# Reordered tiles, sample tail and first norms, and weight loads with one descriptor per partition, in an eight-core decoder step

**Trace summary.** How to read it: one execution, slowest core, us unless ns; L and a number is a source line. 1 busy time by engine, 2 the same in 40 slices (tenths; PEclk the granted TensorE clock), 3 DMA queues, 4 the chain that set the end, 5 groups by cost and what they waited for, 6 DMA issues and landing times.

```text
span 892.8 us, 18892 instructions; the slowest of 8 cores (879.6 to 892.8 us)
## 1 busy us (share of the span) xinstructions
PE 781.7 (88%) x6659; PEld 536.4 (60%) x6659; DVE 391.5 (44%) x899; ACT 357.1 (40%) x884; POOL 160.4 (18%) x203
## 2 busy tenths in 40 slices
PE   3778779898898898898998858787999999999996
PEld 2656657686686686686686636566844444444443
DVE  1565545554654654655655532642412232322112
ACT  3365555566566566466646523432301010101101
POOL 3063333023023023023023310100000010100000
PEclk9898889999999999999999979899999999999999
DMA  9995986243343343341331299157144556535321
GB/s 162 174 199 82 166 158 125 61 109 71 62 108 69 64 108 69 65 107 49 72 96 50 54 178 172 48 125 133 43 162 146 208 196 229 197 145 177 124 88 48
DMA packets 65163, 104.96 MB, mean 118 GB/s; under 512 B 22816, under 2 KB 38112, under 8 KB 63280
## 3 DMA queue, kind: packets, MB, share of 16 engines
q1 hardware_dynamic: 51344, 77.32, 28.8%
q0 software_dynamic: 13440, 26.35, 20.9%
q10 hardware_dynamic: 288, 0.08, 0.1%
HBM read 93.38 MB, written 36.70 MB: 146 GB/s over the span
## 4 chain that ended last, share of the span: by engine, by line
PE 67%; DVE 10%; ACT 9%; issue 8%; DMA 5%; DVEq 1%; ACTq 0%; SPq 0%
PE B L617 26%; PE B L346 19%; PE B L458 7%; PE B L321 5%; PE B L332 4%; DMA aTd<-ast 3%; ACT rr L631 2%; ACT xn L631 2%; PE B L302 2%; DMA xt<-xp 1%; DMA aTs<-ast 1%; DVE mixh L949 1%; DVE Cf L949 1%; ACT numS L631 1%; ACT Dt L631 1%
## 5 line engine op out<-in xcount | busy, mean ns | idle before, releaser
L346 PE MATMUL B<-xn2T,wup 128*128 128x256 bf16 x2048 | 248.5, 279 | 13.8 <-ACT rr L631 13.1
L617 PE MATMUL B<-wdn,aTl 128*128 128x512 bf16 (+1 forms) x1088 | 236.5, 379 | 0.0
L346 PEld LDWEIGHTS B<-xn2T,wup 128*128 128x128 bf16 x2048 | 200.7, 100 | 47.8 <-issue 17.6
L617 PEld LDWEIGHTS B<-wdn,aTl 128*128 128x128 bf16 (+1 forms) x1088 | 106.5, 99 | 126.5 <-issue 0.4
L943 DVE TENSOR_TENSOR ast<-rr 128x512 bf16<-128x512 f32 x116 | 86.4, 749 | 165.7 <-ACT rr L631 144.5
L631 ACT ACTIVATE rr<-B 128x512 f32<-128x512 f32 x132 | 78.1, 595 | 155.9 <-PE B L346 141.3
L943 DVE TENSOR_TENSOR xt<-xt,B 128x512 f32<-128x512 f32 (+1 forms) x68 | 46.7, 687 | 208.4 <-PE B L617 149.7
L631 ACT ACTIVATE junk<-xt 128x1024 bf16<-128x1024 f32 (+1 forms) x17 | 18.0, 1057 | 214.5 <-DVE xt L943 214.5
L458 PE MATMUL B<-w_out_sb,mixT 128*128 128x512 bf16 (+1 forms) x272 | 66.6, 402 | 7.5 <-DVE mixT L943 7.5
L1364 POOL TENSOR_SCALAR_AFFINE_SELECT Dt<-Dt 128x512 f32<-128x512 f32 x16 | 10.3, 644 | 265.6 <-ACT Dt L631 242.0
L458 PEld LDWEIGHTS B<-w_out_sb,mixT 128*128 128x128 bf16 (+1 forms) x272 | 27.9, 104 | 43.5 <-issue 15.8
(11 more groups left out here) (219 smaller groups left out, 920.5 us busy)
## 6 DMA issues: line engine op xcount, KB each, us to landing
aTd<-ast SPq DMA_DIRECT2D x56, 256.0 KB, 3.0
aTl<-aTd SPq DMA_DIRECT2D x14, 1024.0 KB, 6.0
xt<-xp SPq DMA_DIRECT2D x16, 512.0 KB, 6.0
wup<-w_up POOLq DMA_DIRECT2D x8, 1024.0 KB, 21.2
wdn<-w_down POOLq DMA_DIRECT2D x8, 1024.0 KB, 19.3
yp<-xt SPq DMA_DIRECT2D x16, 512.0 KB, 4.7
x2d<-xt SPq DMA_DIRECT2D x14, 512.0 KB, 3.0
xt<-x2d SPq DMA_DIRECT2D x14, 512.0 KB, 6.8
```

Of the source, the lines that this page charges most:

```text
L346: ins = te.matmul(b[:, hf * 256:(hf + 1) * 256], lhsT=wup[f // 4][:, k, (f % 4) * 128:(f % 4 + 1) * 128], rhs=xn2T[g % 2][:, k, :], start= ...
L617: ins = te.matmul(b[0:rows_, :], lhsT=av[:, f, 0:rows_], rhs=wdn[f // 4][:, f % 4, half * 512:(half + 1) * 512], start=f == 0, stop=f == 31)
```

**Starting point.**

| what | value |
|---|---|
| profiled execution, its time | 893.85 us |
| its span (slowest core) | 892.8 us |
| spans of the eight cores | 879.6 to 892.8 us |
| PE, PEld busy | 88%, 60% |
| DVE, ACT, POOL busy | 44%, 40%, 18% |
| chain that ended last | PE 67%, DVE 10%, ACT 9%, issue 8%, DMA 5% |
| weight queue (q0) | 13440 packets, 26.35 MB, 20.9% of 16 engines |

**Task.**

```python
def block(x, pool_ctx, pos, run_mlstm, norm1, w_in, ...):
    u, q, k, v, o, ig, lf = mixer_inputs(x, norm1, w_in, b_gate)   # rmsnorm, one projection
    u_ext = jnp.concatenate([pool_ctx.astype(u.dtype), u], axis=1)
    pool_out = pool_mix(u_ext, pos, w_pool, pool_scale)            # window means - u, 4 small matmuls
    h, mstate = run_mlstm(q, k, v, ig, lf)                         # chunked, carries C, n, m
    x = x + mixer_output(pool_out, h, o, head_gain, w_out, x.dtype) # per-head rmsnorm * sigmoid(o), out projection
    x = x + channel_mixer(x, norm2, w_up, w_down)                  # rmsnorm, relu^2 MLP of 4096
    ...
```

**Patch.** The sample's slot is spread over tiles 12 and 13: its numerators and norm come in tile 12 (with a buffer of its own, `numX`, in the place of `C0b`), its head scaling at the end of tile 12, and its output projection in the middle of tile 13. The transposes of `x2` of tiles 0 and 1 and of `xn` of tiles 3 and 4 move into tiles 1 and 2 (`LATE_TR`). In the last two tiles `head_rstd` and `mix_heads` go ahead of a `fill`; VectorE drains `c0` ahead of a square; a few `fill` counts move. Weight loads are issued without the cut into pieces of 4096 bytes.

```diff
+LATE_TR = (1, 2)
...
+    elif _t == 2:
+        FILL[_t] = {'g': 0, 'u': 2, 'k': 1, 'mh': 0, 'out': 1, 'tr': 3, 'x2': 1}
...
+        FILL[_t] = {'g': 2, 'u': 2, 'k': 2, 'mh': 1, 'out': 0, 'tr': 3, 'x2': 2}
...
 # TensorE
             for t in range(NT):
                 n = t + 2
                 scores(t)
-                if n < NT:
+                if t in LATE_TR:
+                    xn_tr('xn', n, 128)
+                    numerators(t)
                     gates(n)
-                fill(t, 'g')
-                numerators(t)
+                else:
+                    if n < NT:
+                        gates(n)
+                    fill(t, 'g')
+                    numerators(t)
                 if n < NT:
                     fm('u', n)
-                fill(t, 'u')
+                if t == S_SLOT:
+                    mixh_tr(SAMP)
+                    pool_mm(SAMP)
+                if t in LATE_TR:
+                    xn_tr('x2', t - 1, 128)
+                else:
+                    fill(t, 'u')
...
                 state(t)
+                if t in LATE_TR:
+                    fill(t, 'u')
+                if t == S_SLOT - 1:
+                    sample_num()
+                if n < NT and t + 1 >= EARLY:
+                    fm('q', n)
+                if t == S_SLOT:
+                    out_proj(SAMP)
...
+                if t == S_SLOT - 1:
+                    sample_turn()
...
 # ScalarE
                 fill(t, 'g')
+                if t in LATE_TR:
+                    norm2(t - 1)
                 if n < NT:
                     softplus(n)
...
+                if n >= NT:
+                    head_rstd(t, 128, colW[t % 2])
...
-                norm2(t)
+                if t + 1 not in LATE_TR:
+                    norm2(t)
...
 # VectorE
                 head_scale(t)
-                fill(t, 'u')
+                if t == S_SLOT:
+                    pool_mix(SAMP)
+                if n >= NT:
+                    mix_heads(t)
+                if t not in LATE_TR:
+                    fill(t, 'u')
...
                 if n < NT:
                     k_evict(n)
-                fill(t, 'k')
                 if t in C0_SLOTS:
...
                     a_drained(ve.tensor_copy(out=numC[:, :, 8 * e:8 * e + 8], ...), 'c0', e)
+                fill(t, 'k')
                 pool_mix(t)
...
 # GpSimd
             def weights(t, src, sem):
-                ge.dma_start(out=t, in_=src, max_dma_last_dim=4096).then_inc(S(sem), 16)
+                ge.dma_start(out=t, in_=src).then_inc(S(sem), 16)
```

More of the change, by code:

```diff
@@ L32 @@
 S_SLOT = 13
+LATE_TR = (1, 2)
 for _t in range(NT):
     _n = _t + 2
-    A_SEQ += [(_w, _n) for _w in 'guqkv' if _n < NT]
+    _in = _n < NT
+    _s = _t == S_SLOT
+    A_SEQ += ([('g', _n), ('u', _n)] if _in else []) + ([('pool', SAMP)] if _s else []) + ([('q', _n)] if _in else [])
+    A_SEQ += ([('out0', SAMP), ('out1', SAMP)] if _s else []) + ([('k', _n), ('v', _n)] if _in else [])
     A_SEQ += [('c0', _t - 3)] if _t in C0_SLOTS else []
-    A_SEQ += [('pool', _t)] + ([('o', _n)] if _n < NT else []) + [('out0', _t), ('out1', _t)]
+    A_SEQ += [('pool', _t)] + ([('o', _n)] if _in else []) + [('out0', _t), ('out1', _t)]
     M_SEQ += [(_w, _t) for _w in ('qk', 'n01', 'n23')] + ([('cl', _t + 1), ('rb', _t + 1)] if _t + 1 < EARLY else [])
[L39 to L46, removed]
+    M_SEQ += [(_w, _t) for _w in ('c01', 'c23')] + ([('nv', SAMP), ('nt', SAMP)] if _t == S_SLOT - 1 else [])
+    T0_SEQ += [('xn', _n), ('x2', _t - 1)] if _t in LATE_TR else []
+    T0_SEQ += [('xn', _t + 3)] if _t + 1 not in LATE_TR and _t + 3 < NT else []
+    T0_SEQ += [('x2', SAMP)] if _s else []
+    T0_SEQ += [('x2', _t)] if _t + 1 not in LATE_TR else []
+    T1_SEQ += [('kT', _t)] + ([('mh', SAMP)] if _s else []) + [('mh', _t)]
 NA = {k: n for n, k in enumerate(A_SEQ)}
@@ L85 @@
         FILL[_t] = {'g': 1, 'u': 1, 'k': 1, 'mh': 0, 'out': 1, 'tr': 1, 'x2': 1}
+    elif _t < NT - 1:
+        FILL[_t] = {'g': 3, 'u': 3, 'k': 2, 'mh': 1, 'out': 0, 'tr': 2, 'x2': 1}
     else:
-        FILL[_t] = {'g': 3, 'u': 3, 'k': 2, 'mh': 1, 'out': 0, 'tr': 2, 'x2': 1}
+        FILL[_t] = {'g': 2, 'u': 2, 'k': 2, 'mh': 1, 'out': 0, 'tr': 3, 'x2': 2}
 M_FIRST = {}
@@ L125, in ssq_of @@
 def ssq_of(t):
-    return 15 if t == SAMP else t + 1 + (t > S_SLOT)
+    return S_SLOT + 1 if t == SAMP else t + 1 + (t >= S_SLOT)
 def build_nc():
@@ L206, in build_nc @@
         numC = sb("numC", [128, 4, 64]); Zs = sb("Zs", [128, 4, 64], BF16); ogs = sb("ogs", [64, 512])
-        colS = sb("colS", [80, 12]); colSw = sb("colSw", [64, 20]); C0b = sb("C0b", [128, 8, 128], BF16)
+        colS = sb("colS", [80, 12]); colSw = sb("colSw", [64, 20]); C0b = sb("C0b", [128, 8, 128], BF16); numX = sb("numX", [64, 4, 128], at=off["C0b"])
         xn2Ts = sb("xn2Ts", [128, 8, 64], BF16)
@@ L272, in before @@
         def before(t):
-            return S_SLOT if t == SAMP else SAMP if t == S_SLOT + 1 else t - 1
+            return S_SLOT - 1 if t == SAMP else SAMP if t == S_SLOT else t - 1
         def width(t):
@@ L530, in pe_program, with sample_num, sample_turn @@
             xn_tr('xn', 2, 128)
+            def sample_num():
+                free_m('nv', SAMP)
+                c = NM[('qk', SAMP)]
+                te.wait_ge(S('m%d_drained' % (c % 2)), c // 2 + 1)
+                for h in range(4):
+                    ins = te.matmul(m_bank('nv', SAMP)[:, h * 64:(h + 1) * 64], lhsT=vtS[0:64, h, 0:128], rhs=PtS[:, h, :])
+                filled_m(ins, 'nv', SAMP)
+            def sample_turn():
+                free_m('nt', SAMP)
+                c = NM[('nv', SAMP)]
+                te.wait_ge(S('m%d_drained' % (c % 2)), c // 2 + 1)
+                for h in range(4):
+                    ins = te.transpose(out=m_bank('nt', SAMP)[0:64, h * 128:(h + 1) * 128], in_=numC[:, h, :], identity=ident_f[:])
+                filled_m(ins, 'nt', SAMP)
             for t in range(NT):
@@ L546, in pe_program @@
                 state(t)
-                if t == S_SLOT + 1:
-                    xn_tr('x2', SAMP, 64)
+                if t in LATE_TR:
[6 more added lines that the diff above has]
+                    out_proj(SAMP)
                 if n < NT:
-                    if t + 1 >= EARLY:
-                        fm('q', n)
                     fm('k', n)
                     tm('v', n)
+                if t == S_SLOT - 1:
+                    sample_turn()
                 if t in C0_SLOTS:
@@ L563, in pe_program @@
                 fill(t, 'out')
-                if t + 3 < NT:
+                if t + 1 not in LATE_TR and t + 3 < NT:
                     xn_tr('xn', t + 3, 128)
                 if t == S_SLOT:
[L567 to L579, removed]
+                    xn_tr('x2', SAMP, 64)
                 fill(t, 'tr')
-                xn_tr('x2', t, 128)
+                if t + 1 not in LATE_TR:
+                    xn_tr('x2', t, 128)
                 fill(t, 'x2')
[L583 to L586, removed]
             for m in range(M_SEAM, U_ALL):
@@ L770, in num_evict @@
                     se.wait_ge(S('mixh_ready'), t)
-                if t == S_SLOT + 1:
-                    se.wait_ge(S('samp'), SD['mh3'])
                 for w, h0 in (('n01', 0), ('n23', 2)):
@@ L775, in num_evict, with squares @@
                     m_drained(A(numS[:, h0:h0 + 2, :], m_bank(w, t)[:, 0:258].rearrange("p (h t) -> p h t", h=2), AF.Copy), w, t)
-            def squares(t, n, W):
+            def squares(t, n, W, num):
                 c = NM[('nt', SAMP) if t == SAMP else ('n23', t)]
@@ L780, in squares @@
                 for h in range(4):
-                    ins = A(hj[0:n, h, :], numS[0:n, h, 0:128], AF.Square, accum_out=W[0:n, 4 + h:5 + h])
+                    ins = A(hj[0:n, h, :], num[0:n, h, 0:128], AF.Square, accum_out=W[0:n, 4 + h:5 + h])
                 ins.then_inc(S('ssq'), 1)
@@ L865, in act_program @@
                 fill(t, 'g')
+                if t in LATE_TR:
+                    norm2(t - 1)
                 if n < NT:
                     softplus(n)
-                if t == S_SLOT + 1:
-                    norm2(SAMP)
                 num_evict(t)
-                squares(t, 128, colW[t % 2])
+                squares(t, 128, colW[t % 2], numS)
+                if n >= NT:
+                    head_rstd(t, 128, colW[t % 2])
                 if n < NT:
                     u_evict(n)
+                if t == S_SLOT:
+                    mixt(SAMP)
+                if t not in LATE_TR:
+                    fill(t, 'u')
+                if n < NT:
                     gate_exps(n)
-                head_rstd(t, 128, colW[t % 2])
-                fill(t, 'u')
+                    head_rstd(t, 128, colW[t % 2])
                 if t + 1 < EARLY:
@@ L886, in act_program @@
                     decays(t + 1)
+                if t == S_SLOT - 1:
+                    m_filled('nt', SAMP)
+                    c = NA[('c0', 7)]
```

(55 more changed lines are left out.)

**Forecast.** The prediction took TensorE, busy for 88% of the span, to bound the kernel. Gains of 10 + 2.5 + 3 + 3 + 1 = 19.5 us, less 2 us charged for the weight loads, left 876.5 us, range 865 to 890.

**After the run.** Change in run time: +0.88%.

The changed kernel takes 901.68 us (median of 4 runs, 901.09 to 901.82) against 894.06 us: the ratio is 1.0088, with a 95% interval of 1.0064 to 1.0113. It is 7.6 us slower, where 17.6 us faster was forecast. The profiled execution took 901.09 us, its spans 890.7 to 900.0 us. In some executions the cores of one die run at a lower clock and the time is some per cent longer; all medians in this document leave these out.

What follows compares the result with a forecast made beforehand.

Steps and rivals of the forecast that it cites:

- the one from the gaps of TensorE to the sum: Whole kernel: TensorE's gaps and low clock counted as gain, 10 + 2.5 + 3 + 3 + 1 = 19.5 us.
- TensorE's waits for the scaled heads `mixh` and for the sample's `numC`: Sample tail and last two tiles: of waits of 10.5 and 2.9 us, 10 and 2.5 us counted as gone.
- The low clock behind the gaps: Sample's output projection, 6.19 us against 3.65 us for tile 14's: 3 us given back without the gaps.
- TensorE passing the first norms: Opening of tiles 1 and 2: TensorE passes waits for normalised rows; 3 of 6.8 us counted as gain.
- The `numC` wait in eight tiles: TensorE's 12.1 us wait in eight tiles mostly turns into one for `mixT`: 1 us gain.
- Weight loads as whole partitions: Weight loads: no gain on the path, input tiles and activation stores may land later; 2 us charged.
- The prediction's way to the other side: Larger descriptors: first input tiles 5 us later, VectorE stalled 20 us around tiles 13 to 15; about 900 us; slower 0.12.

**Why the prediction was wrong.**

The forecast was 876.5 us, 17.6 us less than the kernel before; measured were 901.68 against 894.06 us, 7.6 us more. The step that failed is the one from the gaps of TensorE to the sum: time gained ahead of a transfer that sets the end of the next stage was counted as time gained at the end.

That transfer, the load of five blocks of down weights that GpSimd issues in tile 13, is the main cause of the outcome. It fills the transfer engines (share 0.98 from 515 to 558 us). The results of the MLP groups must be stored through the same engines before their buffer is free, and these stores then land after 20.7 us (median) instead of 3, the median of the whole run. Before, the sample's slow tail lay over this stretch, which stores little, so most of the load was hidden behind its waits. The change takes the tail away, tile 14 with its twelve MLP groups starts 12.2 us earlier, and meets the load: it takes 57.4 us in place of 40.7. The load starts no earlier, since it waits for the projection of tile 15, which in tile 13 now comes behind the sample's output projection (issue at 514.65 us, 508.87 before).

With the load cut to an eighth tile 14 took 33.7 us and the changed kernel 880.52 us, 6.9 us less than the kernel before with the same cut (887.37 us); with the full load it was 7.6 us more. So the load turns a gain of 6.9 us into a loss of 7.6 us: some 14.5 of the 25.2 us between forecast and measurement (an estimate from these two differences). The rest lies in the other terms: without the load the change would still have brought 7 us and not 17.6.

Point by point:

- *TensorE's waits for the scaled heads `mixh` and for the sample's `numC`, 12.5 us, were counted as gone.* The waits for `mixh` went (10.5 us to none), and the sample's `numC` wait of 2.9 us became one of 2.7 us, for `Cf`, in tile 12. Tiles 11 to 13 gave 5.2 us, and with the load small in both kernels tiles 13 and 14 together are 11.2 us shorter in the changed one (70.7 against 81.9 us), while tile 12 is 5.4 us longer. The prediction placed the sample's scaling in tiles 13 and 14; the change has it in tiles 12 and 13, and tile 14 so runs its MLP groups right into the load. That is where this gain was lost.
- *The low clock behind the gaps, 3 us given back.* The sample's projection fell from 6.19 to 3.61 us, as forecast, but the low clock moved: the output projections of tiles 12 and 13 took 5.13 and 5.30 us, at a granted clock of 0.72 and 0.69, where before they took 3.61 us each at 1.00. So this term came to nothing; why the clock falls there is open. Behind the new waits of tile 14 it is low again, 0.77 from 515 to 558 us. The projection of tile 13, before and after:

```profile
507.38 3.61 PE L458 MATMUL B<-w_out_sb,mixT 128*128 128x512 bf16 x16 [1.99 <-DVE mixT L943]
```

```profile
510.68 5.30 PE L464 MATMUL B<-w_out_sb,mixT 128*128 128x512 bf16 x16 [1.99 <-DVE mixT L975]
```

- *TensorE passing the first norms, 3 us.* Tiles 0 and 1 gave 3.6 us and tile 2 took 4.9 us more, of which 1.2 us are two transposes that moved into it. In sum this was worth nothing: ScalarE and VectorE still do the same chain, and TensorE waits for its later links (6.7 us of waits in tile 2, 3.3 before).
- *The `numC` wait in eight tiles, which was to turn into one for `mixT`, 1 us.* This term was mis-sized: tiles 3 to 10 gave 11.8 us. The waits of 12.1 us for `numC` and 11.3 us for `kT` there became 13.0 us for `mixT`. The wait for `kT` stood in the trace of before and was not costed:

```profile
PE B L467 <- DVE kT L1079: 11.3, 8, 1.7
```

  It probably went by another part of the change: on ScalarE a ReLU now goes ahead of the gate's exponentials, which wait for VectorE.

```diff
 # ScalarE
                     u_evict(n)
+                if t == S_SLOT:
+                    mixt(SAMP)
+                if t not in LATE_TR:
+                    fill(t, 'u')
+                if n < NT:
                     gate_exps(n)
-                head_rstd(t, 128, colW[t % 2])
-                fill(t, 'u')
+                    head_rstd(t, 128, colW[t % 2])
```

ScalarE in one such tile, before (tile 6, scores at 257.68 us) and after (tile 8, scores at 322.55 us):

```profile
266.27 0.51 ACT L631 ACTIVATE rowsP<-rowsP 4x128 f32<-4x128 f32 x2 [1.77 <-DVE rowsP L949]
266.69 0.42 ACT L631 ACTIVATE colW<-colW 128x4 f32<-128x4 f32 x2
267.03 0.60 ACT L631 ACTIVATE rr<-B 128x512 f32<-128x512 f32 x1
```

```profile
329.89 0.60 ACT L655 ACTIVATE rr<-B 128x512 f32<-128x512 f32 x1 [0.51 <-PE B L352]
331.15 0.51 ACT L655 ACTIVATE rowsP<-rowsP 4x128 f32<-4x128 f32 x2 [0.66 <-DVE rowsP L981]
```

  The ReLU comes 9.35 us into the tile before, 7.34 us after, and VectorE's square, state and `kT` behind it move up. This is read from the traces and wasn't run alone.
- *Weight loads as whole partitions, 2 us against.* The direction was right, the size too small, and the place wrong. With the whole-partition descriptors alone the kernel took 903.68 us, 0.86% (0.58 to 1.13) more than before: 3.9 us at the start and 4.6 us in tile 15 and the last "up" groups. In tile 14, where the larger descriptors were feared most, they cost nothing: the tile took 39.2 us with them alone, and with the reordering 57.4 us with whole loads and 57.3 us with pieces. The reordering alone took 898.52 us, 0.27% (0.07 to 0.48) more than before, since its lead of 16.0 us at the start of tile 14 (mean of the cores) is given back in tile 14 (16.6 us) and behind it (6.3 us).

The start shows how the descriptors act. The first weight block and the input tiles, of the transfers issued in the first 30 us (KB each, median us to landing), before and after:

```profile
wk<-w_in POOLq DMA_DIRECT2D x1, 1024.0 KB, 15.7
xt<-xp SPq DMA_DIRECT2D x2, 512.0 KB, 12.3
```

```profile
wk<-w_in POOLq DMA_DIRECT2D x1, 1024.0 KB, 12.7
xt<-xp SPq DMA_DIRECT2D x2, 512.0 KB, 18.0
```

The first weight block lands 3.0 us earlier and the input tiles 5.7 us later (with the descriptors alone 13.4 and 19.3 us); ScalarE's wait for the first tile grows from 1.8 to 6.6 us, and TensorE's wait for that tile's normalised rows from 3.90 to 8.72 us. The Trainium skill ("DMA: Bandwidth & Descriptors", section "Queues, rings and completion order") says that an engine takes turns between the queues it has work for and changes only after a whole packet. The traces agree, if its packets are those that the profile counts: with the weight queue's packets cut from 13440 to 4608 for the same 26.35 MB, that queue's first block got ahead and the input tiles on the other queue fell back.

What stays open: the 5.1 us in tile 15 and the last "up" groups. That stretch took 64.7 us before, 69.8 us after, 71.0 us with the reordering alone and 69.3 us with the descriptors alone, so the two don't add up. It isn't the load of tile 13 (69.0 us against 62.8 us with that load small in both kernels). VectorE waits for a store there in both, before behind the last norm's transposed rows (`xn2T`), after ahead of them:

```profile
619.49 0.69 DVE L943 TENSOR_TENSOR ast<-rr 128x512 bf16<-128x512 f32 x1 [8.87 <-DMA aTs<-ast]
```

```profile
620.35 0.69 DVE L975 TENSOR_TENSOR ast<-rr 128x512 bf16<-128x512 f32 x1 [12.30 <-DMA aTd<-ast]
```

For the reordering the trace suggests the same cause once more, with the load of the last two down blocks, issued at 603.08 us (604.36 before). The last `aTd` store of before, issued ahead of that load, landed after 2.1 us; the one of after, issued behind it since two MLP groups of tile 15 moved to its end, took 12.7 us. No run cut that load.

The prediction's way to the other side, at about 900 us with a chance of 0.12 for slower, named the right place, stores that stall VectorE around tiles 13 to 15, and the late input tiles (5 us; 5.7 us measured). It gave the stall to the larger descriptors, but with the reordering alone and the loads in pieces tile 14 still took 57.3 us. So that its time came near is in part luck.

**What to carry to other kernels.**

Before counting an idle gap as gain, ask what else runs under it: here a 5 MB load was hidden behind the gaps, and the work moved up needed the same transfer engines. A stage whose end is set by a transfer doesn't end earlier because its compute starts earlier; move the transfer too, or put work there that stores nothing. And larger descriptors on a bulk queue aren't free to the transfers beside it, even where they bring the bulk's first block in earlier.

**What the runs showed of the hardware.**

Whole-partition weight descriptors brought the first weight block in 3.0 us earlier and the input tiles 5.7 us later, for the same bytes.

A store of 256 KB, which landed after 2.9 us (median) with the transfer engines at a share of 0.47, took 20.7 us beside a load that kept them at 0.98. Cutting that load's descriptors to a quarter brought the median to 10.9 us but the longest only from 29.4 to 28.7 us, and didn't shorten the stage (57.4 and 57.3 us); cutting its bytes to an eighth did (33.7 us).
